# PEER selection over 64 of the 256 rank pairs, a bf16 look-up of key numbers, and the gathered row stream begun inside selection

## The chip, the cores and the metric

The kernel runs on one core of a Trainium2 chip. The metric is the device time of one execution in microseconds; less is better. Engines are PE (TensorE, matrix products; its weight loads are shown as PEld), DVE (VectorE), ACT (ScalarE), POOL (GpSimd) and SP (SyncE, which here only issues DMAs).

## What is computed

One inference step through two trunk layers for 128 context tokens and 512 latent tokens of width 1024: layer 0 with a gated linear recurrence, layer 1 with windowed attention. Behind either comes PEER, a retrieval over 128 x 128 single-neuron experts, which is what the change touches:

```python
s1, i1 = lax.top_k(s[:, :, 0], 16)            # s: token, head (8), half (2), key (128)
s2, i2 = lax.top_k(s[:, :, 1], 16)
cand = (s1[..., :, None] + s2[..., None, :]).reshape(T, 8, 256)
cidx = (i1[..., :, None] * 128 + i2[..., None, :]).reshape(T, 8, 256)
best, pos = lax.top_k(cand, 16)
eidx = jnp.take_along_axis(cidx, pos, axis=-1)
gate = jax.nn.softmax(best, axis=-1)
hb = gelu(einsum('tkd,td->tk', u[eidx], x))    # k: 8 heads x 16 experts
y = einsum('tk,tkd->td', gate * hb, v[eidx])
```

## The kernel before, in words

`peer` (line 1387) does one layer's PEER in four stages, one block of the five engines' programs after the other. T = 640 tokens are NT = 5 tiles of 128.

1. `peer_scores`: norm, queries, scores against the keys; per tile, head and half the 16 best values and key numbers, into `vals` and `idxs` (fp32).
2. `peer_select`: DVE's loop over the five tiles (a *round* each, t = 0 to 4). It adds all 16 x 16 pairs of a head's two lists (line 908), finds the 16 best (MAX8, FIND_INDEX8, MATCH_REPLACE8, lines 913 to 923), splits each position into two ranks (929 to 932) and looks the key numbers up by an equality mask against 0..15 (935), a product with the key numbers (940) and a sum over 16 (945), all in fp32. Behind them stand the softmax's tail (947 to 951), the expert numbers `sidx` (954) and weights `sgate` (957). PE transposes a round's three rows (893) ahead of the last early tile of a round, after waiting for `rows`; ACT copies them to `picks` (870). ACT also does the softmax's exponential (868) behind the second tile of a round; DVE waits for it.
   - Beside this run *early hidden tiles* (class `EarlyHidden`): SP loads 128 experts' u vectors (0.5 MB, two buffers), ACT makes their bf16 high half (752), POOL the low half (756, here "a low"), PE 24 bf16 products (792) for the 384 tokens that are done densely, ACT a gelu (768) and a store. The order on ACT is gelu of tile m-1, then high half of tile m+1. Layer 0 has 10 tiles ahead of the rounds and 6 per round, layer 1 has 8 and 8.
   - In layer 0 the next layer's modulation is worked out too (class `Modulation`, twelve pieces): SP loads 2 MB, PE 16 row matmul records (83), ACT copies the row (95), PE makes columns of it (89) and DVE adds a bias (100). Pieces 0 and 1 come first; in PE's round t pieces 2t+2 and 2t+3 stand ahead of its first and second tile. DVE's adds for them stand at the end of its round t. Piece n's column matmuls wait for `colr` >= n + 1; `colr` starts at 2 and each add of DVE raises it by one.
3. `peer_gates`: DVE builds one-hot masks of 16 tokens at a time (24 units) in bf16 (1079 to 1084), PE multiplies them to a dense table of gates, ACT copies it out; early hidden tiles go on (36). Here also begins the *sparse part* (class `SparseRows`): for the other 256 tokens (two tiles of 128) the u and v rows of the chosen experts are gathered one expert per token and step: 256 steps with u (a dot product with x, line 1005) and 256 with v (a scaled sum, 1017). POOL issues the indirect DMAs (991; 128 rows of 4 KB, 0.52 MB each) into a ring of NR = 8 row buffers; gather n waits until DVE has done step n - 8. In this stage the 8 first gathers are issued, and 64 steps are done from the third unit on.
4. `peer_experts`: 128 tiles of 128 experts. The first ones still need their hidden products (52 in layer 0, 44 in layer 1, the rest were early tiles); every tile is multiplied by its gates on DVE (1357) and with the tile of v on PE (1264, twelve matmul records). DVE does the remaining sparse steps between the tiles, 9 parts of time reckoned to a tile with hidden products, 5 to one without; POOL issues their gathers as the ring allows.

## Time and profile before

| | us |
|---|---|
| median of three runs | 4738.79 |
| lowest, highest | 4733.55, 4744.90 |
| the profiled execution, its span | 4742.51, 4740.70 |

| engine | busy us | share |
|---|---|---|
| PE | 4022.3 | 85% |
| DVE | 3167.6 | 67% |
| POOL | 1802.5 | 38% |
| ACT | 947.4 | 20% |

The DMA queues moved 1086.71 MB in the span, 536.94 MB of it by POOL's gathers. Stretches of the two layers' PEER stages, in us of the span: selection 1076 to 1338 and 3236 to 3485, gates 1339 to 1620 and 3485 to 3770, experts 1620 to 2584 and 3770 to 4721. Busy shares are means over stages that have different limits, so they are read by stretch. In the rows, "idle before" or a bracket names what the engine waited for in front of an operation; DMA share is the mean busy share of the 16 DMA engines, and PEclk the granted clock of PE as a share of full speed. Lines are those of the kernel before.

### The profile page before, as it was taken

The numbers are of one execution on the slowest core, as the hardware profiler recorded it, in microseconds if no ns is written. First come the engines' busy times: TensorE is split into PE (matmuls) and PEld (weight loads), VectorE is DVE, ScalarE is ACT, GpSimd is POOL, SyncE is SP. The second block draws the span as 40 slices with busy tenths as digits, with TensorE's granted clock in tenths as the row PEclk, the third lists the DMA queues.
The fourth block names the chain that finished last, engine by engine and source line by source line (L and its number), as shares of the span: only waits on it lengthen the run. The fifth ranks groups of instructions, "written<-read, shape, count | busy, mean of one in ns | idle before, by whom it ended". The sixth has DMA issues, their size and how long they took to land. (4 is left out here: it accounts for less than half of the span.)

```text
span 4740.7 us, 53729 instructions
## 1 busy us (share of the span) xinstructions
PE 4022.3 (85%) x18234; PEld 2300.0 (49%) x18234; DVE 3167.6 (67%) x5799; ACT 947.4 (20%) x1311; POOL 1802.5 (38%) x1188
## 2 busy tenths in 40 slices
PE   6998984997877799998898967897878799979898
PEld 2666663553445444443344555464445444433333
DVE  1455556366979777786665667267969777776665
ACT  1101100112345311110000245112445411100000
POOL 0000000003467677665562000003567577766552
PEclk7999996998989899998999989999988899989999
DMA  7111100115578899999996100113468899999996
GB/s 268 34 39 38 37 28 24 49 45 204 214 259 326 323 401 398 397 395 386 386 394 235 36 10 0 56 57 96 147 233 330 305 398 401 401 390 392 387 392 259
DMA packets 394670, 1086.71 MB, mean 229 GB/s; under 512 B 33664, under 2 KB 178304, under 8 KB 387968
## 3 DMA queue, kind: packets, MB, share of 16 engines
q0 software_dynamic: 147456, 536.94, 29.1%
q1 hardware_dynamic: 220544, 465.76, 28.0%
q10 hardware_dynamic: 26496, 81.80, 4.5%
q8 instruction: 96, 1.57, 0.1%
q14 instruction: 78, 0.64, 0.0%
HBM read 998.65 MB, written 85.72 MB: 229 GB/s over the span
## 5 line engine op out<-in xcount | busy, mean ns | idle before, releaser
L1264 PE MATMUL ex_ps_p<-ex_vst_p,ex_gh_p 128*128 128x512 f32 x3072 | 1382.3, 608 | 118.4 <-DMA ex_vst_p<-in_v 118.4
L1264 PEld LDWEIGHTS ex_ps_p<-ex_vst_p,ex_gh_p 128*128 128x128 f32 x3072 | 595.8, 196 | 849.4 <-issue 741.3
L756 POOL TENSOR_TENSOR eh_ulo_sl_p<-eh_ust_sl_p,eh_uhi_sl_p 128x1024 bf16<-128x1024 f32 x88 | 233.8, 2661 | 2035.1 <-ACT eh_uhi_sl_p L752 2035.1
L991 POOL DMA_INDIRECT sp_rows_p<-in_u,sidx_p x512 | 724.8, 1416 | 319.0 <-DVE sp_rows_p L1005 165.8
L991 POOL DMA_INDIRECT sp_rows_p<-in_v,sidx_p x512 | 655.9, 1281 | 432.1 <-DVE ex_acc_p L1017 305.5
L1005 DVE SCALAR_TENSOR_TENSOR sp_rows_p<-sp_rows_p,xs_p 128x1024 f32<-128x1024 f32 x512 | 684.4, 1374 | 69.4 <-DMA sp_rows_p<-in_u,sidx_p 61.2
L1017 DVE SCALAR_TENSOR_TENSOR ex_acc_p<-sp_rows_p,sp_gsp_p,ex_acc_p 128x1024 f32<-128x1024 f32 x512 | 643.7, 1283 | 49.6 <-DMA sp_rows_p<-in_v,sidx_p 15.0
L343 PE MATMUL rec_psA<-rec_hT,rec_wst 128*128 128x128 f32 (+1 forms) x1024 | 310.7, 451 | 50.8 <-DMA rec_wst<-in_rec_w_in 41.8
L792 PE MATMUL eh_psH_sl_p<-h_hi_p,eh_uhi_sl_p 128*128 128x384 bf16 x704 | 237.6, 337 | 78.2 <-POOL eh_ulo_sl_p L756 78.1
L792 PE MATMUL ex_ps_p<-h_hi_p,ex_uhi_p 128*128 128x384 bf16 x768 | 255.6, 333 | 56.7 <-DVE ex_ulo_p L1345 56.6
L628 PE MATMUL ps_psA_p<-ps_hT_p,ps_wst_p 128*128 128x128 f32 (+1 forms) x1024 | 287.3, 440 | 16.3 <-ACTq L168 16.3
L1357 DVE TENSOR_TENSOR ex_gh_p<-ex_est_p,ex_gst_p 128x384 f32<-128x384 f32 x160 | 89.2, 557 | 283.5 <-DMA ex_est_p<-hidden 183.7
L792 PE MATMUL ex_ps_p<-h_lo_p,ex_uhi_p 128*128 128x384 bf16 x768 | 255.5, 333 | 0.0
L792 PE MATMUL ex_ps_p<-h_hi_p,ex_ulo_p 128*128 128x384 bf16 x768 | 255.1, 332 | 0.0
L792 PE MATMUL eh_psH_sl_p<-h_hi_p,eh_ulo_sl_p 128*128 128x384 bf16 x704 | 236.8, 336 | 0.0
L792 PE MATMUL eh_psH_sl_p<-h_lo_p,eh_uhi_sl_p 128*128 128x384 bf16 x704 | 236.5, 336 | 0.0
L1100 PE MATMUL gt_ps_p<-gt_ohh_p,gt_oh_p 128*128 128x128 bf16 x768 | 120.1, 251 | 129.1 <-DVEq L1085 118.7
L1345 DVE TENSOR_TENSOR ex_ulo_p<-ex_ust_p,ex_uhi_p 128x1024 bf16<-128x1024 f32 x96 | 117.7, 1226 | 156.9 <-ACT ex_uhi_p L1301 147.9
L756 POOL TENSOR_TENSOR eh_ulo_gt_p<-eh_ust_gt_p,eh_uhi_gt_p 128x1024 bf16<-128x1024 f32 x72 | 187.8, 2616 | 90.3 <-ACT eh_uhi_gt_p L752 89.7
L628 PEld LDWEIGHTS ps_psA_p<-ps_hT_p,ps_wst_p 128*128 128x128 f32 x1024 | 155.0, 194 | 128.4 <-issue 125.4
L343 PEld LDWEIGHTS rec_psA<-rec_hT,rec_wst 128*128 128x128 f32 x1024 | 152.1, 199 | 129.1 <-issue 119.8
L1140 ACT ACTIVATE gt_gs_p<-gt_ps_p 128x1024 f32<-128x1024 f32 x96 | 181.0, 1991 | 152.0 <-PE gt_ps_p L1101 151.9
(242 smaller groups left out, 5822.8 us busy)
## 6 DMA issues: line engine op xcount, KB each, us to landing
ex_vst_p<-in_v SPq DMA_DIRECT2D x256, 512.0 KB
gates<-gt_gs_p ACTq DMA_DIRECT2D x24, 2048.0 KB
ex_ust_p<-in_uT SPq DMA_DIRECT2D x96, 512.0 KB
ex_gst_p<-gates SPq DMA_DIRECT2D x64, 768.0 KB
eh_ust_sl_p<-in_uT SPq DMA_DIRECT2D x88, 512.0 KB
eh_ust_gt_p<-in_uT SPq DMA_DIRECT2D x72, 512.0 KB
ex_est_p<-hidden SPq DMA_DIRECT2D x40, 768.0 KB
ada_wst<-in_ada_w SPq DMA_DIRECT2D x12, 2048.0 KB
```

Source lines behind the costliest of these rows:

```text
L343: last = nc.tensor.matmul(out, lhs, rhs, start=(k == 0), stop=(k == KD - 1))
L628: last = nc.tensor.matmul(psA[s % 2][:, col], wst[s][:, k, :], hT[:, k, tok], start=(k == 0), stop=(k == KD - 1))
L756: self.nc.gpsimd.tensor_tensor(self.u_lo[s][:], self.ust[s][:], self.u_hi[s][:], ALU.subtract).then_inc(self.ul, 1)
L792: last = nc.tensor.matmul(ps[:], a[:, k, :], b[:, k, :], start=(m == 0), stop=(m == len(prods) - 1))
L991: pool.indirect_dma_start(out=self.rows[n % self.NR][:], out_offset=None, in_=src, in_offset=bass.IndirectOffsetOnAxis(ap=self.sidx[:, b, ...
L1005: nc.vector.scalar_tensor_tensor(row[:], row[:], 1.0, self.xs[:, b, :], op0=ALU.mult, op1=ALU.mult, accum_out=self.hsp[:, b, k:k + 1]).the ...
L1017: nc.vector.scalar_tensor_tensor(to[:], row[:], self.gsp[:, b, k:k + 1], to[:], op0=ALU.mult, op1=ALU.add).then_inc(self.row_used, 1)
L1100: nc.tensor.matmul(o, oh1[r][:, at, :, e], ohh[r][:, at, :, e], start=True, stop=False)
L1140: nc.scalar.activation(gs[b % 2][:, :, TE * q:TE * q + TE].rearrange("p j t -> p t j"), ps[(4 * b + q) % 3][:], ACT.Copy).then_inc(ev, 1)
L1264: last = nc.tensor.matmul(psO[b][:, BANK * x:BANK * x + BANK], gh[q][:, P * b:P * b + P], vst[q][:, BANK * x:BANK * x + BANK], start=start ...
L1345: nc.vector.tensor_tensor(u_lo[n % 2][:], ust[n % 2][:], u_hi[n % 2][:], ALU.subtract).then_inc(ul, 1)
L1357: nc.vector.tensor_tensor(gh[q][:].rearrange("p (b t) -> p b t", t=TB), src.rearrange("p (b t) -> p b t", t=TB), gst[g % 2][:, :, q, :], A ...
```

## The change

- Candidates are only the 64 pairs of ranks that the blocks of `PAIRS` cover (rank pairs outside them can't be among the 16 best, since more than 16 pairs stand ahead of each), laid out as 16 + 24 + 16 + 8 values a head. MAX8, FIND_INDEX8 and MATCH_REPLACE8 work on 64 values in place of 256.
- A position is turned into its two ranks by arithmetic (`places`), since the layout is no longer 16 x 16.
- The look-up is in bf16 (key numbers are below 128): one equality operation and one product for both halves, 4096 elements each, then sums by halving, the last into the fp32 `row`. `idxs` is bf16 from `peer_scores` on.
- `SparseRows` is set up ahead of selection. POOL issues the 8 first gathers behind the lows of round 0, and behind the lows of each of rounds 1 to 4 ten more, in one block; DVE does ten dots in each of these rounds, three behind `top`, three behind `places` and four at the round's end: 40 in all. The gates stage does dots 40 to 103 from its first unit on, the experts stage the rest.
- DVE's loop over the rounds is written out, and its adds for modulation pieces 2t and 2t+1 stand in round t behind `look_up`; the last two stand behind the rounds.
- Of the blocks, gates and experts keep what else they did. PE's, ACT's and SP's programs of selection are unchanged.

```diff
+PAIRS = ((0, 0, 1, 16), (16, 1, 3, 8), (40, 4, 4, 4), (56, 8, 8, 1))
+NPAIR = 64
...
         def _(pool):
-            eh.loop_pool(pool, tiles)
+            eh.start_pool(pool)
+            for m in range(before + per):
+                eh.take_low(pool, m, m % 2)
+            pool.wait_ge(rows, 1)
+            for d in range(sparse.NR):
+                sparse.gather(pool, d)
+            for t in range(1, NT):
+                for x in range(per):
+                    eh.take_low(pool, before + per * t + x, x % 2)
+                for d in dots_of(t):
+                    sparse.gather(pool, sparse.NR + d)
...
+        def dots_of(t):
+            done = lambda n: dots * max(0, n - 1) // (NT - 1)
+            return range(done(t), done(t + 1))
...
+            def some(t, part):
+                of = dots_of(t)
+                for d in of[len(of) * part // 3:len(of) * (part + 1) // 3]:
+                    sparse.step(dve, d)
+
+            def candidates(t):
+                first, second = vals[:, t, 0:PH, :], vals[:, t, PH:2 * PH, :]
+                for at, a, na, nb in PAIRS:
+                    form = [P, PH, na, nb]
+                    nc.vector.tensor_tensor(cand[:, :, at:at + na * nb].rearrange("p h (a b) -> p h a b", b=nb),
+                                            first[:, :, a:a + na].unsqueeze(3).to_broadcast(form),
+                                            second[:, :, 0:nb].unsqueeze(2).to_broadcast(form), ALU.add)
...
+            def look_up(t):
+                nc.vector.tensor_tensor(eq[:].rearrange("p j (k w) -> p j k w", w=W),
+                                        ab[:].unsqueeze(2).to_broadcast([P, 2, TK, W]),
+                                        count[:].unsqueeze(1).to_broadcast([P, 2, TK, W]), ALU.is_equal)
+                dve.drain()
+                e4 = eq[:].rearrange("p j (k h s x) -> p (j k h) s x", h=PH, x=2, s=TK // 2)
+                nc.vector.tensor_tensor(e4, e4, pairidx[:].rearrange("p j k h x -> p (j k h) x").unsqueeze(2)
+                                        .to_broadcast([P, 2 * TK * PH, TK // 2, 2]), ALU.mult)
+                dve.drain()
+                n = TK * W // 2
+                while n > W:
+                    nc.vector.tensor_tensor(eq[:, :, 0:n], eq[:, :, 0:n], eq[:, :, n:2 * n], ALU.add)
+                    dve.drain()
+                    n //= 2
+                dve.wait_ge(trs, t + 1)
+                nc.vector.tensor_tensor(row[:, 0:2, :], eq[:, :, 0:n], eq[:, :, n:2 * n], ALU.add)
...
+            for t in range(NT):
+                candidates(t)
+                top(t)
+                some(t, 0)
+                places(t)
+                some(t, 1)
+                look_up(t)
+                if mod:
+                    for s in range(2):
+                        mod.dve(dve, 2 * t + s, s)
                 dve.wait_ge(ex_out, t + 1)
...
+                some(t, 2)
...
@@ peer_gates
-            done = lambda n: first_dots * max(0, n - 2) // (NU - 2)
+            done = lambda n: start_dots + (first_dots - start_dots) * n // NU
...
@@ peer
-    first_dots = 64
+    select_dots, first_dots = 40, 104
```

## Rows read from the trace of the kernel before

**Rows 1.** busy time of each engine by stretch; PEclk, DMA share, GB/s end the row
```profile
1076.00:1338.00 262.00, 209.16 (x1263) 113.32 (x1263) 187.06 (x422) 85.99 (x113) 107.52 (x40) 0.92 0.56 207
1339.00:1620.00 281.00, 206.63 (x1632) 141.74 (x1632) 256.34 (x226) 142.48 (x120) 203.92 (x108) 0.88 0.86 318
1620.00:2104.00 484.00, 464.03 (x1846) 234.77 (x1847) 381.71 (x544) 78.36 (x106) 330.20 (x243) 0.99 1.03 394
2104.00:2584.00 480.00, 426.44 (x947) 185.54 (x946) 302.71 (x286) 2.05 (x2) 253.28 (x198) 0.94 0.97 364
3236.00:3485.00 249.00, 199.31 (x1167) 114.16 (x1167) 190.86 (x448) 92.31 (x117) 126.29 (x48) 0.95 0.45 139
...
3770.00:4191.00 421.00, 398.42 (x1560) 199.87 (x1560) 334.04 (x500) 66.30 (x90) 292.46 (x215) 0.97 1.03 395
4191.00:4721.00 530.00, 468.84 (x1032) 204.11 (x1032) 340.94 (x321) 0.00 (x0) 286.70 (x226) 0.94 0.99 370
```

**Rows 2.** timeline of PE, and a piece of the chain that ended last
```profile
4144.78 2.74 PE L1264 MATMUL ex_ps_p<-ex_vst_p,ex_gh_p 128*128 128x512 f32 x6
...
4148.39 4.07 PE ex_ps_p L792 x24
```

**Rows 3.** timeline of ACT, copies ending a round; DVE's last operation in selection
```profile
3441.88 0.49 ACT L870 ACTIVATE picks_p<-sl_ps_p 128x384 f32 x1 [4.49 <-PE sl_ps_p L893]
...
3478.32 0.49 ACT L870 ACTIVATE picks_p<-sl_ps_p 128x384 f32 x1 [2.97 <-PE sl_ps_p L893]
...
3451.62 0.23 DVE L957 COPY sgate_p<-sl_row_p 128x128 f32 x1 [0.19 <-issue]
```

**Rows 4.** timeline of POOL: low halves at round ends, layers 0 and 1
```profile
1258.87 3.85 POOL L756 TENSOR_TENSOR eh_ulo_sl_p<-eh_ust_sl_p,eh_uhi_sl_p 128x1024 bf16<-128x1024 f32 x1 [3.72 <-ACT eh_uhi_sl_p L752]
...
1292.94 2.30 POOL L756 TENSOR_TENSOR eh_ulo_sl_p<-eh_ust_sl_p,eh_uhi_sl_p 128x1024 bf16<-128x1024 f32 x1 [1.62 <-ACT eh_uhi_sl_p L752]
1298.80 3.60 POOL L756 TENSOR_TENSOR eh_ulo_sl_p<-eh_ust_sl_p,eh_uhi_sl_p 128x1024 bf16<-128x1024 f32 x1 [3.55 <-ACT eh_uhi_sl_p L752]
...
3462.98 2.13 POOL L756 TENSOR_TENSOR eh_ulo_sl_p<-eh_ust_sl_p,eh_uhi_sl_p 128x1024 bf16<-128x1024 f32 x1 [2.66 <-ACT eh_uhi_sl_p L752]
...
3471.61 2.13 POOL L756 TENSOR_TENSOR eh_ulo_sl_p<-eh_ust_sl_p,eh_uhi_sl_p 128x1024 bf16<-128x1024 f32 x1 [2.67 <-ACT eh_uhi_sl_p L752]
```

**Rows 5.** groups of DVE by line, selection as it is
```profile
L940 DVE TENSOR_TENSOR sl_eq_p<-sl_eq_p,sl_it_p 128x2048 f32<-128x2048 f32 x20 | 62.6, 3170 | 0.8
...
L908 DVE TENSOR_TENSOR sl_cand_p<-sl_vt_p 128x2048 f32<-128x2048 f32 x10 | 22.9, 2292 | 0.8
```

**Rows 6.** timeline of DVE: MAX8 of 128 and 256; a bf16 line, min/median/max
```profile
1072.00 1.06 DVE L700 MAX8 ps_v_p<-ps_sc_p 128x8 f32<-128x128 f32 x5
...
1099.36 2.72 DVE L913 MAX8 sl_best_p<-sl_cand_p 128x8 f32<-128x256 f32 x8
...
L1081 DVE TENSOR_TENSOR gt_oh_p<-gt_pk_p,gt_keyrow_p x48: 1209/1212/3154, 1342.0 to 3742.2; 128x2048 bf16<-128x2048 bf16 x48
```

**Rows 7.** gathers' line, min/median/max; timeline of POOL in the expert stage
```profile
L991 POOL DMA_INDIRECT sp_rows_p<-in_u,sidx_p x512: 934/1325/1992, 1339.4 to 4134.8; - x171
...
1635.76 1.98 POOL L991 DMA_INDIRECT sp_rows_p<-in_u,sidx_p  x1 [0.30 <-issue]
...
1647.76 1.98 POOL L991 DMA_INDIRECT sp_rows_p<-in_u,sidx_p  x1 [0.30 <-issue]
```

**Rows 8.** timeline of DVE: dots beside them; three dots in the chain
```profile
1635.71 1.22 DVE L1005 SCALAR_TENSOR_TENSOR sp_rows_p<-sp_rows_p,xs_p 128x1024 f32<-128x1024 f32 x1
...
1654.35 1.23 DVE L1005 SCALAR_TENSOR_TENSOR sp_rows_p<-sp_rows_p,xs_p 128x1024 f32<-128x1024 f32 x1 [0.16 <-DMA sp_rows_p<-in_u,sidx_p]
...
3957.10 3.44 DVE sp_rows_p L1005 x6
```

**Rows 9.** timeline of PE: columns and first tile of layer 0's last round
```profile
1303.11 1.05 PE L89 MATMUL ada_psc_p<-strips,ada_rows_p 128*128 128x2 f32 x8 [0.72 <-ACT ada_rows_p L95]
1304.03 0.32 PE L792 MATMUL eh_psH_sl_p<-h_hi_p,eh_uhi_sl_p 128*128 128x384 bf16 x1
```

More of the change, by code:

```diff
@@ L793, in hidden_products, with peer_select @@
     return last
-def peer_select(nc, cst, vals, idxs, picks, sidx, sgate, early, before, per, tag, ada=None):
+PAIRS = ((0, 0, 1, 16), (16, 1, 3, 8), (40, 4, 4, 4), (56, 8, 8, 1))
+NPAIR = 64
+def peer_select(nc, cst, vals, idxs, picks, early, before, per, sparse, dots, tag, ada=None):
     W = PH * TK
@@ L804, in peer_select @@
         sem = lambda n: nc.alloc_semaphore(n + tag)
[L805 to L806 removed]
+        cand, cand2 = sb("sl_cand", [P, PH, NPAIR]), sb("sl_cand2", [P, PH, NPAIR])
         best, pos = sb("sl_best", [P, PH, TK]), sb("sl_pos", [P, PH, TK], U32)
[L808 to L810 removed]
+        shifted = sb("sl_shifted", [P, 2, W], U32)
+        rank, start, start2 = sb("sl_rank", [P, W]), sb("sl_start", [P, W]), sb("sl_start2", [P, W])
+        ab = sb("sl_ab", [P, 2, W], BF16)
+        count = sb("sl_count", [P, TK, W], BF16)
+        pairidx = sb("sl_pairidx", [P, 2, TK, PH, 2], BF16)
+        eq = sb("sl_eq", [P, 2, TK * W], BF16)
         ex = sb("sl_ex", [P, W])
@@ L926, in _, with places @@
                 dve.drain().then_inc(ex_in, 1)
-                pf = pos[:].rearrange("p h k -> p (h k)")
-                nc.vector.tensor_scalar(half[:, 0, :], pf, 4, None, ALU.logical_shift_right)
-                nc.vector.tensor_scalar(half[:, 1, :], pf, 15, None, ALU.bitwise_and)
+            def places(t):
+                p = pos[:].rearrange("p h k -> p (h k)")
+                for j in range(2):
+                    nc.vector.tensor_scalar(shifted[:, j, :], p, 3 - j, None, ALU.logical_shift_right)
@@ L931, in _ @@
                 dve.drain()
-                nc.vector.tensor_copy(halff[:], half[:])
+                nc.vector.tensor_scalar(rank[:], shifted[:, 0, :], -1.0, 0.0, ALU.add, ALU.max)
                 dve.drain()
-                for j in range(2):
-                    nc.vector.tensor_tensor(eq[j][:], halff[:, j, :].unsqueeze(2).to_broadcast([P, W, TK]),
-                                            cst.iota[:, 0:TK].unsqueeze(1).to_broadcast([P, W, TK]), ALU.is_equal)
+                nc.vector.scalar_tensor_tensor(rank[:], shifted[:, 1, :], -6.0, rank[:], op0=ALU.add, op1=ALU.max)
@@ L1026, with peer_gates @@
 GATE_TILES = 3
-def peer_gates(nc, cst, picks, gates, early, sparse, first_dots, tag):
+def peer_gates(nc, cst, picks, gates, early, sparse, start_dots, first_dots, tag):
     TB, TU, TI, TE, RING, SPAN = 32, 16, 2, 8, 3, 6
```

90 lines of the change are left out of this document (39 added, 51 removed).

## The prediction, made before the change was built or run

> **What bounds the kernel now.** I read the stretches first [rows 1], then in each stretch the waits. Each of the two PEER layers has four stages; three matter here, and each has another limit.
>
> *Experts* (1620 to 2584 us, 3770 to 4721 us). The 16 DMA engines are busy over their whole time (share 1.03 and 0.97 to 0.99) at 394 GB/s in the first part and 364 to 370 in the second, PE is busy 95% and 88% [rows 1]. So DMA is the bound, and PE is close behind: twelve fp32 matmuls a tile, six of which take 2.74 us, the last record's own length of 0.59 among it, so 0.43 apart, and for tiles with hidden products 24 bf16 ones in 4.07 us, which is 0.16 apart and 3.9 a tile [rows 2]. A tile costs PE 5.2 us, one with hidden products 9.1 us. *Gates* (1339 to 1620, and much the same in layer 1): DVE is the bound, 256 of 281 us busy [rows 1]. *Selection* (262 and 249 us) is bound by neither DMA (share 0.56 and 0.45) nor a single engine [rows 1]. In the last round of layer 1 DVE is done at 3451.6 and the round still takes 36.4 us (3441.88 to 3478.32) [rows 3], and DVE's own work for a round is 38; five such rounds and eight first tiles are nearly the stage's 249 us. What paces it is the loop of the early hidden tiles: PE ends a tile, ACT takes gelu and the high half, POOL the low half (2.13 us), PE the next. It gives a pair of low halves in 8.6 us (3462.98 to 3471.61) [rows 4]. In layer 0 a round has six tiles and two pieces of the next layer's modulation, and takes 39.9 us (1258.87 to 1298.80) [rows 4].
>
> **What the faster selection arithmetic gives.** Per token tile, old: DVE is busy 187 and 191 us over five tiles [rows 1], 38 a tile, among it two multiplications of 3.2 us and the sum of candidates, 2.3 [rows 5]. New, from the nearest rows: eight MAX8 on 256 values take 2.72 us, five on 128 values 1.06, so 0.33 and 0.20 apart [rows 6] and some 0.14 at 64; with FIND and REPLACE worked out in the same way top() is about 7.6 us, candidates 1.4. places() is 13 operations on 128 values, each about the length of a MAX8 on as many (0.28, some 0.20 apart), and eight drains: 3.4. look_up(): the two 4096-element bf16 operations go by the gates' 2048-element bf16 line, 1.21 us at its median [rows 6], so 2.3 each; the halving sums 1.2 + 0.6 + 0.3 + 0.3; with drains 7.2. Together some 20 us with the softmax's tail, 17 to 18 less per tile. The upper end of look_up() is one element per cycle, as in the fp32 row of 2292 ns for 2048 [rows 5]: 13 us.
>
> These 17 us are not on the path: the last round of layer 1 shows what the stage does with DVE away, 36.4 us [rows 3], 1.5 below DVE's own 38. What comes besides is that low halves which overlap DVE's fp32 two-input operations took 3.60 and 3.85 us where others take 2.13 [rows 4]. I take 5 us off per layer for both, of 0 to 8.
>
> **What the moved gathers cost in selection.** POOL's program becomes: the lows of a round, then 8 gathers (after round 0) or 10 (after rounds 1 to 4) in one block, then the lows of the next round. Behind a waiting gather stand all further lows, behind these PE's hidden products, and behind these ACT's gelu and copies. A gather's price: shortest, median and longest record are 0.93, 1.33 and 1.99 us, and 0.30 stands between two of them, so they start 1.24, 1.63 or 2.3 us apart [rows 7]. DVE has small operations and a few dots beside a block; I take 1.45 us, nearer the short end, so 14.5 us for ten (12.4 to 20).
>
> The Trainium skill (SBUF — State Buffer, section "Who interferes with whom") says that a DVE instruction with two SBUF inputs holds up GpSimd's reads but not its writes, and infers that writing descriptors isn't held up. By it every gather would cost 1.24 us, and the total would come out some 14 us below mine. The rows speak against it: the gather at 1635.76, beside a dot with two inputs at 1635.71, took 1.98 us [rows 7, 8].
>
> *Layer 1.* After the last low of a round the next one begins 2.7 us later [rows 4], so a block of ten delays the loop by 14.5 - 2.7 = 11.8 us, and the first block (8 x 1.45 = 11.6) by 8.9. Three blocks between rounds and the first: 3 x 11.8 + 8.9 = 44. The fifth stands at the end: the last low ends about when the last picks copy begins (3478.3) [rows 3], and the stage ends 7 to 8 us later (3485) [rows 1]; it will be 16: +8. With -5: **+47 us**. DVE is no limit: its round of 20 + 10 dots x 1.15 = 33 us fits into the 48 us that POOL now takes.
>
> *Layer 0.* Here the order of DVE matters. In round t PE's modulation piece 2t+2 waits (colr) for the add of piece 2t, which stood at the end of DVE's round t-1 and now stands in round t behind look_up(t). DVE's round t can only begin when round t-1 has done its ten dots. The ring holds 8 rows, the last gathered in the block before; dots 9 and 10 wait for the block behind the lows of round t-1. Let B be the end of these lows. Chain from B: issue 1.45, landing 4.6 (the gather of 1647.76 to 1649.74 brings the row that a dot uses at 1654.35 after a wait [rows 7, 8]; I allow 3 to 7), second landing 1.45, dot 1.2: 8.7. Then candidates and top 9.0, three dots 3.45 [rows 8], places 3.4, three dots 3.45, look_up 7.2, add 0.2: 35.4. PE's columns, until the next tile starts (0.9 behind their start, and 0.3 of waiting): 36.6. Now that tile starts 8.8 us behind B (B = 1295.2, the modulation's columns at 1303.11, the tile at 1304.03) [rows 4, 9]. So each of rounds 2, 3, 4 is 27.8 us longer: 83. Round 1 follows the first block, with no dot left over and candidates and top done beforehand: first landing 6.0, three dots 4.1, places 3.4, dots 3.45, look_up and add 7.4, columns 1.2: 25.5 - 8.8 = 16.7. End of stage +8 as above, the 5 us off, and 4 us, an estimate from the clock of this stage (0.92, against 0.99 where PE doesn't wait [rows 1]), for PE after such pauses. Sum, rounded, **+107 us**.
>
> **Gates.** 64 dots as before, spread over 24 units in place of 22; the 8 first gathers are gone from POOL. DVE's work is the same, some of its bf16 operations are stretched, the longest to 3154 ns against a median of 1212 [rows 6], so -3 us a layer (-8 to +3): **-6**.
>
> **Experts.** 40 gathers of 0.52 MB less per layer: 21 MB, 5.7% of the 365 MB that layer 0's stage moves (484 us at 394 and 480 at 364 GB/s). All of it at 395 GB/s would be 53 us a layer. But steps go by PE's pace, 9 for tiles with hidden products against 5. Of the 128 tiles 52 (layer 0) and 44 (layer 1) have hidden products. The first part now takes 484/52 = 9.3 and 421/44 = 9.6 us a tile [rows 1]; PE needs 9.1: -11 and -20. The second, 480/76 and 530/84 = 6.3 us, has 5.4% fewer bytes, so 5.97 (PE's floor 5.2): -26 and -29. Together **-86** (-60 to -106).
>
> **Sum.** 107 + 47 - 6 - 86 = +62. The profiled execution took 4742.5 us (span 4740.7 and 1.8 around it), 3.7 above the median of the three runs, 4738.8. So 4804 against the former and about **4801 us** against the latter, +1.3%.
>
> **Rivals.**
> (1) The wait for the modulation's add costs nothing, because DVE gets there earlier than I read from the order. Then layer 0 pays blocks only: low of the next tile ready at B + 16.6, against 8.8: 3 x 7.8 + 4.8 + 8 - 5 = 31. Total -14: 4725, the side of faster. For it: the wait is nowhere in the trace of before; against it: the order of the instructions in the diff. It decides where the chain from B falls under 16.6 us; 0.10, and 0.06 for a mild form near no change.
> (2) The experts give much less, since PE is 95% busy: -40 in place of -86, 4847. For it the first part's 9.3 against 9.1; against it the second part, where PE is busy 88% at a DMA share of 0.97 to 0.99 [rows 1]. 0.13.
> (3) The bf16 look-up does not run at two elements a cycle, so that the new arithmetic isn't what it says: 5.8 us more in each of four rounds of layer 0, 4824. For it the innermost count of 2 in its broadcast; against it the gates' line, which has that same pattern [rows 6]. 0.09.
> (4) Gathers cost 1.24 us each, because nothing on DVE holds up their descriptors: in layer 1 three blocks lose 2.1 us, the first 1.7 and the last 2, 10 in all, layer 0 some 4: 4787. 0.17. Or 2.0 us, towards the longest records, with DVE and the modulation's loads in the way: some 5.5 more for each of five blocks in layer 1, and some 1.5 in each chain of layer 0: 4835. 0.10.
> The short form of (4) is what the rule of the Trainium skill cited above would give (SBUF — State Buffer, "Who interferes with whom").
>
> My forecast's own case has 0.35.
>
> The range reaches from the mild form of (1) to (2): 4750 to 4850. A measurement can tell 0.2%, some 9.5 us. Faster by that 0.11, within it 0.07, slower 0.82.
>
> **What would show it.** Layer 0's picks copies (ACT) some 66 us apart in place of 40, layer 1's some 48 in place of 36 to 38; PE waiting in front of the modulation's column matmuls for DVE, 20 us and more, three times, some 16 once; gathers in blocks of ten on POOL, and in DVE's waits the ninth and tenth dot of a round waiting for their rows; DVE's select operations 20 us a tile; the expert stages 37 and 49 us shorter at an unchanged DMA share. I am wrong if layer 0's rounds stay under 55 us, or if the expert stages give over 60 us each.

## The result, and the profile after

| | us | ratio to before, 95% interval |
|---|---|---|
| before, median of 4 runs | 4741.5 | |
| the changed kernel, median of 4 runs | 4860.6 (4855.7 to 4864.5) | 1.0255 (1.0240 to 1.0271) |
| its profiled span | 4862.4 | |

The change makes the kernel 2.55% slower. I had forecast slower, by 1.3%, with 4850 as the end of my range: the sign was right, the time lies outside. The stage lengths say at once where. They are measured from the first low half of selection to the first operation of the gates on DVE, to the first low half of the expert stage, to the first write of the output. The times between picks copies are those of the five rounds.

| us | layer 0: selection | gates | experts | layer 1: selection | gates | experts |
|---|---|---|---|---|---|---|
| before | 257.9 | 283.9 | 961.2 | 237.7 | 285.8 | 952.9 |
| changed | 412.9 | 283.0 | 925.7 | 286.7 | 282.0 | 907.6 |
| difference | +155.0 | -0.9 | -35.5 | +49.0 | -3.8 | -45.3 |
| predicted | +107 | -6 (both) | -37 | +47 | | -49 |

One term of six is wrong, layer 0's selection. First the stretches of the changed kernel, in the columns of [rows 1]: selection and both parts of the experts in layer 0, then the same of layer 1.

```profile
1076.00:1497.00 421.00, 214.84 (x1263) 117.20 (x1263) 173.59 (x578) 85.95 (x113) 134.23 (x88) 0.76 0.50 188
...
1776.00:2258.00 482.00, 475.73 (x1878) 241.29 (x1879) 373.97 (x498) 77.12 (x106) 313.58 (x233) 0.99 1.02 389
2258.00:2716.00 458.00, 411.40 (x950) 182.59 (x949) 272.29 (x269) 3.61 (x5) 217.75 (x167) 0.95 0.93 343
3369.00:3655.00 286.00, 208.02 (x1167) 116.30 (x1167) 189.78 (x531) 91.63 (x117) 164.71 (x96) 0.88 0.60 206
...
3922.00:4322.00 400.00, 380.67 (x1527) 193.67 (x1525) 302.66 (x434) 65.89 (x90) 260.49 (x189) 0.98 1.01 387
4322.00:4842.00 520.00, 471.38 (x1072) 205.70 (x1070) 324.25 (x307) 0.49 (x1) 270.13 (x212) 0.96 0.98 365
```

Against [rows 1], DMA still runs at 1.02 and 389 GB/s in the first part of the experts; these stages are shorter because they move less (345 MB in layer 0's, 365 before). In selection of layer 0 the granted clock of PE is 0.76 where it was 0.92, with the same 1263 matmuls in 421 us that were in 262: PE stands still. The copies that end a round, from ACT's timeline, two neighbours of each layer:

```profile
1240.60 0.49 ACT L891 ACTIVATE picks_p<-sl_ps_p 128x384 f32 x1 [3.05 <-PE sl_ps_p L914]
...
1319.02 0.49 ACT L891 ACTIVATE picks_p<-sl_ps_p 128x384 f32 x1 [3.05 <-PE sl_ps_p L914]
...
3588.20 0.49 ACT L891 ACTIVATE picks_p<-sl_ps_p 128x384 f32 x1 [4.29 <-PE sl_ps_p L914]
...
3636.54 0.49 ACT L891 ACTIVATE picks_p<-sl_ps_p 128x384 f32 x1 [4.29 <-PE sl_ps_p L914]
```

78.4 us from one to the next in layer 0 (40 before, 66 forecast), 48.3 in layer 1 (36 before [rows 3], 48 forecast). What PE waits for in layer 0's selection (total, times, longest), and the longest wait in PE's timeline:

```profile
PE ada_psc_p L89 <- DVE modT L100: 140.4, 4, 39.4
...
PE eh_psH_sl_p L792 <- POOL eh_ulo_sl_p L756: 18.9, 14, 2.4
```

```profile
1324.39 1.92 PE L83 MATMUL ada_psr_p<-ada_wst_p,cond 128*32 128x512 f32 x16 [1.61 <-DMA ada_wst_p<-in_ada_w]
1365.74 1.84 PE L89 MATMUL ada_psc_p<-strips,ada_rows_p 128*128 128x2 f32 x8 [39.43 <-DVE modT L100]
```

The predicted wait is there, four times: the columns of a modulation piece wait for DVE's add of the piece before. I had written "20 us and more, three times, some 16 once"; it is 25.5 once and 36.5 to 39.4 three times. The other waits of PE are small or no news (for the modulation's loads 30.4 us, 20.5 of them once ahead of the rounds, as 22.3 before the change), so nearly the whole surplus lies in the chain from the end of a round's low halves (B) to the adds. Here is that chain for one round. POOL:

```profile
1316.04 2.12 POOL L756 TENSOR_TENSOR eh_ulo_sl_p<-eh_ust_sl_p,eh_uhi_sl_p 128x1024 bf16<-128x1024 f32 x1 [1.62 <-ACT eh_uhi_sl_p L752]
1318.31 0.95 POOL L1056 DMA_INDIRECT sp_rows_p<-in_u,sidx_p  x1
1319.58 0.94 POOL L1056 DMA_INDIRECT sp_rows_p<-in_u,sidx_p  x1 [0.31 <-issue]
...
1328.57 0.94 POOL L1056 DMA_INDIRECT sp_rows_p<-in_u,sidx_p  x1 [0.60 <-issue]
1334.30 1.01 POOL L1056 DMA_INDIRECT sp_rows_p<-in_u,sidx_p  x1 [4.79 <-DVE sp_rows_p L1070]
1335.32 4.20 POOL L756 TENSOR_TENSOR eh_ulo_sl_p<-eh_ust_sl_p,eh_uhi_sl_p 128x1024 bf16<-128x1024 f32 x2
```

B is 1316.04 + 2.12 = 1318.16. The gathers take 0.94 us and start 1.24 apart, but the tenth waits 4.8 us for a dot to free its row. Then DVE:

```profile
1326.99 1.29 DVE L1070 SCALAR_TENSOR_TENSOR sp_rows_p<-sp_rows_p,xs_p 128x1024 f32<-128x1024 f32 x1 [23.25 <-DMA sp_rows_p<-in_u,sidx_p]
...
1332.79 1.22 DVE L1070 SCALAR_TENSOR_TENSOR sp_rows_p<-sp_rows_p,xs_p 128x1024 f32<-128x1024 f32 x1 [4.50 <-DMA sp_rows_p<-in_u,sidx_p]
...
1333.94 0.89 DVE L929 TENSOR_TENSOR sl_cand_p<-vals_p 128x128 f32<-128x128 f32 x4
1334.75 5.13 DVE L933 COPY sl_pairidx_p<-idxs_p 128x256 bf16<-128x256 bf16 x2
1339.96 1.11 DVE L939 MAX8 sl_best_p<-sl_cand_p 128x8 f32<-128x64 f32 x8
...
1347.57 1.22 DVE L1070 SCALAR_TENSOR_TENSOR sp_rows_p<-sp_rows_p,xs_p 128x1024 f32<-128x1024 f32 x1
...
1365.43 0.23 DVE L100 TENSOR_TENSOR modT<-ada_psc_p,ada_bias_p 128x8 f32<-128x8 f32 x2
```

| from B on, us | predicted | measured |
|---|---|---|
| ninth dot starts | 6.05 | 8.8 |
| tenth dot starts after it | 1.45 | 5.8 |
| its own length | 1.2 | 1.2 |
| candidates and top | 9.0 | 13.6 |
| dots, places, dots | 10.3 | 10.2 |
| look_up and add | 7.4 | 7.9 |
| sum | 35.4 | 47.5 |

So 12 us a round: 7.1 of them before the tenth dot is done, 4.6 in two bf16 copies. One of the two is held and the other is not, by the shortest, median and longest record of the line (in ns):

```profile
L933 DVE COPY sl_pairidx_p<-idxs_p x2: 281/2606/4932, 1334.8 to 1339.6; 128x256 bf16<-128x256 bf16 x2
```

The same stands in the two neighbouring rounds (4.94 us at 1256.07 and at 1413.43). In layer 1 the same two copies take

```profile
3548.03 0.49 DVE L933 COPY sl_pairidx_p<-idxs_p 128x256 bf16<-128x256 bf16 x2
```

What lies beside the late landing, from the issues of the modulation's loads and the DMA queues between 1318 and 1336 us (packets, MB, share of 16 engines):

```profile
L75 SPq DMA_DIRECT2D ada_wst_p<-in_ada_w x2: 333/333/333, 1315.2 to 1318.9; - x2
...
DMA to landing us min/median/max: 14.6/14.6/14.6
...
q1 hardware_dynamic: 418, 4.47, 60.0%
q0 software_dynamic: 706, 2.61, 36.6%
```

Two pieces of 2 MB are issued at 1315 and 1319, just when the ninth and tenth row are fetched, and the queue that carries them (with one 0.5 MB load of u vectors) takes more of the DMA engines than the gathers do. Layer 1, which has no such loads, points the same way: in its rounds 1 to 3 the first row of the block is used 5.2 to 6.1 us behind B and the next 2.2 to 2.9 behind that. That is the suspicion; these traces alone don't show that one causes the other.

### The profile page after: what moved, and what is told of

It reads as the page before. It is cut to its first block and busy times, and to the rows that moved or that the text cites. A ratio compares the mean times of both kernels' runs of the same rounds, so it can differ in the third digit from the quotient of the medians.

```text
span 4862.4 us, 53609 instructions
## 1 busy us (share of the span) xinstructions
PE 4016.9 (83%) x18234; PEld 2304.9 (47%) x18234; DVE 3059.9 (63%) x5921; ACT 945.5 (19%) x1311; POOL 1751.1 (36%) x1188
## 5 line engine op out<-in xcount | busy, mean ns | idle before, releaser
L1322 PE MATMUL ex_ps_p<-ex_vst_p,ex_gh_p 128*128 128x512 f32 x3072 | 1367.2, 603 | 89.4 <-DMA ex_vst_p<-in_v 89.4
L756 POOL TENSOR_TENSOR eh_ulo_sl_p<-eh_ust_sl_p,eh_uhi_sl_p 128x1024 bf16<-128x1024 f32 x88 | 202.6, 2311 | 2138.7 <-ACT eh_uhi_sl_p L752 2138.6
L1070 DVE SCALAR_TENSOR_TENSOR sp_rows_p<-sp_rows_p,xs_p 128x1024 f32<-128x1024 f32 x512 | 702.5, 1410 | 240.7 <-DMA sp_rows_p<-in_u,sidx_p 207.6
L1056 POOL DMA_INDIRECT sp_rows_p<-in_u,sidx_p x512 | 699.2, 1366 | 302.0 <-DVE sp_rows_p L1070 161.2
```

The lines of the kernel that those rows point to most:

```text
L756: self.nc.gpsimd.tensor_tensor(self.u_lo[s][:], self.ust[s][:], self.u_hi[s][:], ALU.subtract).then_inc(self.ul, 1)
L1056: pool.indirect_dma_start(out=self.rows[n % self.NR][:], out_offset=None, in_=src, in_offset=bass.IndirectOffsetOnAxis(ap=self.sidx[:, b, ...
L1070: nc.vector.scalar_tensor_tensor(row[:], row[:], 1.0, self.xs[:, b, :], op0=ALU.mult, op1=ALU.mult, accum_out=self.hsp[:, b, k:k + 1]).the ...
L1322: last = nc.tensor.matmul(psO[b][:, BANK * x:BANK * x + BANK], gh[q][:, P * b:P * b + P], vst[q][:, BANK * x:BANK * x + BANK], start=start ...
```

## The experiments

My theory on the result: layer 0 loses in a loop (DVE's adds stand behind its whole round, and the round behind POOL's block), as predicted, and the loop is 12 us longer than I summed because (a) the modulation's loads delay the landing of the ninth and tenth row and (b) POOL's low halves hold the copies. Rivals: the new arithmetic itself is slow; the adds' place alone, or the block alone, is the cause; landing is late for a reason of the gathers' own. All kernels below are the changed kernel with the edit shown, and ratios are to the kernel before. Their stage lengths stand in one table at the end of this section; each comes from one profiled execution, and how far two such profiles of the same program can differ is said below the table.

**The adds earlier.** The adds of the next two pieces move right behind the write of rows(t), where nothing of the dots of the third part stands before them.

```diff
-                    for s in range(2):
-                        mod.dve(dve, 2 * t + s, s)
                 dve.wait_ge(ex_out, t + 1)
...
+                    for s in range(2):
+                        mod.dve(dve, 2 * t + 2 + s, s)
                 some(t, 2)
```

> The adds of modulation pieces 2t+2 and 2t+3 go back behind DVE's rows(t), ahead of the round's last four dots; pieces 0 and 1 stay in round 0. All else is the changed kernel (4861 us, layer 0's selection 413 us from first low to the gates' first DVE operation, 258 before). Theory (the adds stand behind a chain of dots, candidates, top and look_up that starts at the gathers): PE no longer waits 39 us for DVE in front of the column matmuls; what is left of a round is POOL's block (17 us until the tenth gather, which waits for a dot) and perhaps some us of waiting for rows at the last tile: rounds of about 53 us in place of 78.5, layer 0's selection about 310, in all 4745 to 4770 us. Rival (POOL's block alone makes the rounds long, the adds only wait along): rounds stay near 78 us and the time near 4860.

Measured: 4748.6 us, 1.0002 (0.9992 to 1.0013). PE's waits in layer 0's selection:

```profile
PE eh_psH_sl_p L792 <- POOL eh_ulo_sl_p L756: 36.1, 17, 6.3
...
PE sl_ps_p L914 <- DVEq L1020: 12.7, 2, 6.3
```

The time is where the theory expected it, and no wait for the modulation's add is left; rounds take 44 to 57 us. This one move takes the profiled span from 4862.4 to 4754.2 us, 105 of these 108 in layer 0's selection. What is late next is POOL, which now owns the largest wait. Experts keep their gain, so this kernel shows the bare exchange: selection +50 and +52, experts -42 and -45.

**Fewer dots.** 32 in place of 40, so that each round has 8, as many as the ring has rows.

```diff
-    select_dots, first_dots = 40, 104
+    select_dots, first_dots = 32, 96
```

> 32 in place of 40 dots in selection: eight a round, which the ring of eight rows holds, so that no dot of a round waits for the block behind that round's lows; gates still do 64, the experts 8 more per layer. Theory (the ninth and tenth dot tie DVE to POOL's block): layer 0's rounds fall from 78.5 to 42 to 46 us though the adds stand where they are, its selection to about 275 us; layer 1's selection from 287 to about 267; the experts give back some 16 us for both layers. In all about 4715 us. Rival (the cost goes with the number of gathers in selection): a fifth of the loss goes, 4830 to 4840 us.

Measured: 4812.3 us, 1.0132 (1.0115 to 1.0149); rounds of 62 us, PE waits 24 us for the adds in place of 39. Both expectations miss. With 8 dots a round still uses rows that were gathered in the block behind the previous round's lows; the first dot of round t waits for B just as the ninth of round t-1 did. DVE, with B = 1296.26:

```profile
1304.66 1.22 DVE L1070 SCALAR_TENSOR_TENSOR sp_rows_p<-sp_rows_p,xs_p 128x1024 f32<-128x1024 f32 x1 [8.25 <-DMA sp_rows_p<-in_u,sidx_p]
...
1310.32 1.22 DVE L1070 SCALAR_TENSOR_TENSOR sp_rows_p<-sp_rows_p,xs_p 128x1024 f32<-128x1024 f32 x1 [4.43 <-DMA sp_rows_p<-in_u,sidx_p]
```

Both late landings are still there, 8.4 and 5.7 us. What drops out of the chain is candidates and top (13.6) and three dots (3.5), and places, now beside a low half, takes 5.3 in place of 3.3: from B to the adds 31.8 us in place of 47.5. It gets shorter and doesn't open. A ring of 8 rows gives slack of 8 dots only if the gathers are issued as soon as rows are free, and here they stand in a block.

**No dots in selection.** The new arithmetic and the first 8 gathers stay.

```diff
-    select_dots, first_dots = 40, 104
+    select_dots, first_dots = 0, 64
```

> No dots in selection (0, then 64 in the gates); the new arithmetic and the eight first gathers behind round 0 stay. Theory (selection's arithmetic isn't on the path, 5 us a layer at most): layer 0's selection about 256 us, layer 1's 240, gates and experts as before the change: 4725 to 4740 us in all, within 0.3% of the kernel before. Rival (DVE's 17 us less per tile come through): 4570 to 4600 us.

Measured: 4725.9 us, 0.9959 (0.9946 to 0.9971). The time is in the theory's range. Together with the 8 first gathers, which stay in selection, the new arithmetic is a small gain, 1.0 and 5.6 us in the selections and 2 and 4 in the gates. Round 1, which follows those gathers, is 2.4 and 7.4 us longer than before, so the arithmetic alone gives some 3 and 13. It takes 59 us off DVE's busy time in layer 0's selection (187 to 129), and almost nothing off the time, since DVE wasn't the pace there. The rival "the arithmetic is slow" falls.

**Gathers interleaved.** Two behind each of the first five low halves of a round, adds where the change has them.

```diff
                 for x in range(per):
                     eh.take_low(pool, before + per * t + x, x % 2)
-                for d in dots_of(t):
-                    sparse.gather(pool, sparse.NR + d)
+                    for d in of[len(of) * x // 5:len(of) * (x + 1) // 5] if x < 5 else ():
+                        sparse.gather(pool, sparse.NR + d)
```

> The ten gathers of a round stand two behind each of its first five lows in place of one block behind the last; adds and dots as in the changed kernel. Theory (the block behind the lows is what the ninth and tenth dot wait for, and what holds POOL): dots nine and ten get their rows a round's length earlier, so DVE's adds are ready in time; layer 0's rounds about 42 us, its selection about 265; layer 1's selection about 248 in place of 287, since the gaps between lows (1.7 to 2.7 us) take up most of two gathers (2.5 us): in all about 4675 us, below the kernel before. Rival (the place of the adds in DVE's order costs by itself): PE still waits in front of the column matmuls, rounds of 60 us and more, 4760 us and more.

Measured: 4762.8 us, 1.0033 (1.0020 to 1.0045). The theory, 4675 us, misses; the rival has the time, though its rounds of 60 us and more are only the first, 66. In rounds 2 to 4 no dot waits for a block any more, and they are 54 us; PE still waits for the add, as the rival said:

```profile
PE ada_psc_p L89 <- DVE modT L100: 55.9, 4, 26.8
```

DVE's round, from the exponential that ACT takes in it to the next adds, is 42 to 43 us long, and PE is ready for them 32 to 34 us after the exponential. In layer 1 round 1 takes 58.5 us and the others 46 to 47, 6 to 11 more than before. POOL's timeline shows why:

```profile
3402.68 1.76 POOL L1057 DMA_INDIRECT sp_rows_p<-in_u,sidx_p  x1
3404.74 1.97 POOL L1057 DMA_INDIRECT sp_rows_p<-in_u,sidx_p  x1 [0.30 <-issue]
3406.73 3.37 POOL L756 TENSOR_TENSOR eh_ulo_sl_p<-eh_ust_sl_p,eh_uhi_sl_p 128x1024 bf16<-128x1024 f32 x1
3410.24 2.82 POOL L1057 DMA_INDIRECT sp_rows_p<-in_u,sidx_p  x1 [0.15 <-issue]
```

These gathers take 1.76 to 2.82 us in place of 0.94 (of the 48 in this stage 22 take 1.66 or more, in the changed kernel 2), and the low half between them 3.37 in place of 2.13, with DVE's two-input operations beside them. Interleaving spreads the gathers' cost and doesn't remove it.

**Light loads.** Tests (a). Only the first eighth of each modulation piece is loaded in the rounds; the rest of it is left out.

```diff
-                        mod.sp(sp, 2 * t + 2 + x, x)
+                        n = 2 * t + 2 + x
+                        sp.wait_ge(mod.rowp, n + 1)
+                        sp.dma_start(mod.wst[x][:, 0:1, :], mod.ada_w[n][:, 0:1, :]).then_inc(mod.w_in[x], 16)
```

> The changed kernel with the modulation's loads made light: in the first layer's selection rounds only the first eighth of each of the ten ada_w pieces 2 to 11 is loaded (0.26 MB in place of 2.1 MB; this part of the computation, the next layer's modulation weights, is left out, all instructions of PE, DVE and ACT stay). Theory (two pieces of 2 MB fill the DMA engines when the ninth and tenth row are fetched, so the ninth dot starts 8.8 us behind the end of a round's lows and the tenth 5.8 us after it, where I had 6.0 and 1.45): the ninth dot at about +5.5, the tenth 2 to 3 behind it, six to seven us off each of three rounds, rounds of about 72 us in place of 78.5, the first selection about 390 us in place of 413, the whole about 4838 us. Rival (the rows land late for another reason, the gathers' own issue): rounds stay at 78, the whole at 4861 us.

Measured: 4816.6 us, 1.0153 (1.0135 to 1.0171); rounds of 68.4 us, selection 376.5. The lows at the end of the same round and the start of the next, and DVE's two dots and the copies:

```profile
1293.76 2.13 POOL L756 TENSOR_TENSOR eh_ulo_sl_p<-eh_ust_sl_p,eh_uhi_sl_p 128x1024 bf16<-128x1024 f32 x1 [1.62 <-ACT eh_uhi_sl_p L752]
...
1308.90 2.13 POOL L756 TENSOR_TENSOR eh_ulo_sl_p<-eh_ust_sl_p,eh_uhi_sl_p 128x1024 bf16<-128x1024 f32 x1
...
1302.24 1.28 DVE L1072 SCALAR_TENSOR_TENSOR sp_rows_p<-sp_rows_p,xs_p 128x1024 f32<-128x1024 f32 x1 [20.77 <-DMA sp_rows_p<-in_u,sidx_p]
...
1304.36 1.23 DVE L1072 SCALAR_TENSOR_TENSOR sp_rows_p<-sp_rows_p,xs_p 128x1024 f32<-128x1024 f32 x1 [0.83 <-DMA sp_rows_p<-in_u,sidx_p]
...
1306.32 0.49 DVE L935 COPY sl_pairidx_p<-idxs_p 128x256 bf16<-128x256 bf16 x2
```

The ninth dot is at B + 6.35 (B = 1295.89), the tenth 2.1 behind it: the landing was late because of the loads. The rival (late for a reason of the gathers' own) falls. The gain of 10 us a round is more than the 6 to 7 that I expected, since the copies come down from 5.13 to 0.49 us as well. They now run ahead of the next low halves (the first at 1308.90) and not beside them. From B to the adds it is now 37.6 us, against 35.4 forecast: what is left is 0.3 and 0.7 in the two landings, 0.8 in candidates and top (0.49 of it the copies, which my sum didn't have) and 0.4 in the rest.

**Candidates early.** Tests (b): the copies leave the chain, the loads stay.

```diff
+                if t + 1 < NT:
+                    candidates(t + 1)
                 dve.wait_ge(ex_out, t + 1)
```

> The changed kernel with candidates(t+1) moved up on DVE, from the start of round t+1 to the wait for the softmax's exponential in round t. Theory (the two copies of pairidx take 5.1 us behind the ninth and tenth dot because POOL's two low halves run beside them, and 0.5 us elsewhere): the copies leave the chain from the end of the lows to the modulation's adds, 5 to 6 us off each of three rounds, rounds of about 73 us in place of 78.5, the whole about 4845 us. Rival (whatever stands behind the tenth dot is held up by the low halves just as much, the first MAX8 or the dots): rounds stay at 77 to 79, the whole at 4856 to 4864 us.

Measured: 4842.3 us, 1.0198 (1.0169 to 1.0228), near the 4845 expected; rounds of 72 us, 73 expected. DVE, then POOL, in the same round:

```profile
1321.46 1.22 DVE L1072 SCALAR_TENSOR_TENSOR sp_rows_p<-sp_rows_p,xs_p 128x1024 f32<-128x1024 f32 x1 [23.21 <-DMA sp_rows_p<-in_u,sidx_p]
...
1327.07 1.22 DVE L1072 SCALAR_TENSOR_TENSOR sp_rows_p<-sp_rows_p,xs_p 128x1024 f32<-128x1024 f32 x1 [4.38 <-DMA sp_rows_p<-in_u,sidx_p]
...
1332.68 1.11 DVE L946 MAX8 sl_best_p<-sl_cand_p 128x8 f32<-128x64 f32 x8
...
1320.31 0.94 POOL L1058 DMA_INDIRECT sp_rows_p<-in_u,sidx_p  x1 [0.31 <-issue]
1321.55 1.94 POOL L1058 DMA_INDIRECT sp_rows_p<-in_u,sidx_p  x1 [0.30 <-issue]
...
1329.52 2.14 POOL L756 TENSOR_TENSOR eh_ulo_sl_p<-eh_ust_sl_p,eh_uhi_sl_p 128x1024 bf16<-128x1024 f32 x1
```

The dots are as late as before (5.6 us apart), the first MAX8 follows at once, and the second, at 1332.68, runs at its usual 1.11 us in the middle of the two low halves (4.21 from 1329.52). So the low halves hold the copies and not whatever stands there. The two copies take 0.49 us in their new place.

**Both.** The last two edits at once.

> Both edits at once: the modulation's loads made light (only the first eighth of ada_w pieces 2 to 11 is loaded in the rounds, so that part of the computation is left out) and candidates(t+1) moved up. If the late landing and the held copies together are what my sum for a round lacked (8.8 and 5.8 for 6.0 and 1.45, 5.1 for 0.5), the rounds come down to 66 or 67 us, the value that I had predicted, and the whole to about 4820 us. If the two are one and the same delay seen twice, the gain is that of the larger alone: rounds of 72 us, the whole 4838 us.

Measured: 4819.6 us, 1.0152 (1.0134 to 1.0169), rounds of 68.2 us, those of the light loads alone (68.4). Neither branch has both numbers: the whole time is the first one's, the rounds lie between the two. What decides is the comparison with the light loads: moving candidates gives 6.8 us a round where the loads are heavy and 0.2 where they are light, so (a) and (b) don't add up. The late landing pushes the copies into the low halves; without it they escape. The loads are at the root of 10 of the 12 us, 4.6 of them by way of the copies.

**Adds and gathers.** The first and the fourth edit together.

> The modulation's adds of the next two pieces moved right behind rows(t), and the gathers of a round issued two behind each of its first five low halves in place of a block. Theory (the first layer's cost is a loop of two parts, adds behind the whole of DVE's round and lows behind the block of gathers; each alone was undone before and left rounds of 44 to 57 and of 54 us): with both undone the first layer's rounds are 44 to 47 us, its selection about 280 us, the second layer's about 275 us, the whole 4705 to 4725 us. Rival (POOL still pays for every gather, in whatever place, and loses in selection what the expert stages give): rounds of 50 us, the whole 4735 to 4755 us.

Measured: 4715.7 us, 0.9934 (0.9920 to 0.9948), as the theory expected: faster than the kernel before and, by 0.25% with intervals that just meet, than its arithmetic alone. Selection in layer 0, its experts, and the same of layer 1; then PE's largest wait in layer 0's selection:

```profile
1084.00:1374.00 290.00, 222.34 (x1263) 117.95 (x1263) 190.48 (x565) 85.24 (x113) 155.23 (x88) 0.89 0.74 270
...
1655.00:2571.00 916.00, 876.74 (x2792) 416.38 (x2793) 637.08 (x750) 77.96 (x107) 534.04 (x400) 0.98 0.99 375
3233.00:3505.00 272.00, 206.32 (x1167) 115.24 (x1167) 195.68 (x523) 91.26 (x116) 179.81 (x96) 0.94 0.66 216
...
3789.00:4701.00 912.00, 852.61 (x2596) 399.50 (x2597) 628.30 (x741) 67.02 (x91) 531.82 (x400) 0.97 0.99 373
```

```profile
PE eh_psH_sl_p L792 <- POOL eh_ulo_sl_p L756: 37.2, 18, 4.9
```

The loop is open; of its 155 us 31 are left in layer 0, and 34 of 49 in layer 1. That remainder is POOL's time.

**Four variants of it.** With candidates(t+1) early as above; with the gathers in groups of three and four behind the second, fourth and sixth low half; with 20 dots in place of 40; and the first two together.

```diff
-                    for d in of[len(of) * x // 5:len(of) * (x + 1) // 5] if x < 5 else ():
+                    for d in of[len(of) * (x // 2) // 3:len(of) * (x // 2 + 1) // 3] if x in (1, 3, 5) else ():
```

> The kernel with the adds moved and the gathers interleaved (4715.7 us, 0.9934), and candidates(t+1) moved up into the wait for the exponential as well. If DVE's chain to rows(t) still sets the first layer's rounds of 44 to 53 us, 2 us of candidates off each round make the whole 4705 to 4710 us; if POOL's lows and gathers set them, as the 37 us of PE's waits for low halves in that stage suggest, it stays at 4713 to 4718 us.

> As the kernel with adds moved and gathers interleaved, but the gathers stand three and four together behind the second, fourth and sixth low half of a round in place of two behind each of the first five. If the loop PE, ACT, POOL runs over pairs of tiles, so that a gap behind a pair hides more of them, 4700 to 4710 us; if a low half waits for what stands before it wherever that is, the same 4712 to 4720 us.

> As the kernel with adds moved and gathers interleaved, with 20 dots a layer in selection in place of 40 (first_dots 84 in place of 104). Theory: a gather in selection costs what it gives in the expert stages, so nothing is gained by more of them: between 40 dots (0.9934) and none (0.9959, with only the new arithmetic) lies a flat optimum, 4705 to 4720 us. Rival: interleaved gathers are nearly free, so half of them loses half of the 85 us that the expert stages gained, less what selection gains: 4728 us or more.

> The three moves together: adds behind rows(t), gathers three and four together behind the second, fourth and sixth low half, candidates(t+1) in the wait for the exponential. Alone on top of the first two moves the third gave 13 us (4702.9) and the grouping 11 us (4704.6). If they are two causes (DVE's chain and POOL's order) 4690 to 4695 us; if both only take the same first layer's waits for low halves, 4699 to 4706 us.

| us | median | ratio, 95% interval |
|---|---|---|
| candidates early | 4702.9 | 0.9919 (0.9904 to 0.9933) |
| gathers in groups | 4704.6 | 0.9916 (0.9901 to 0.9932) |
| 20 dots | 4710.7 | 0.9935 (0.9921 to 0.9949) |
| candidates early and groups | 4701.3 | 0.9916 (0.9901 to 0.9932) |

Two expectations hold in full (groups 4700 to 4710, 20 dots 4705 to 4720) and the last in its second branch (4699 to 4706); candidates early came out 2 us below its faster branch. The first two shorten layer 0's selection from 289 to 278 us each, and both together leave it there. Their ratios differ from 0.9934 by less than the two intervals allow to tell apart, so a gain in the whole time isn't shown for either. 20 dots cost selection 15 and 29 us less than 40, and the experts get 22 and 16 less: an even trade, 0.9935 against 0.9934. The best of these kernels are 0.8% faster than the one before.

| us | layer 0: selection, experts | layer 1: selection, experts |
|---|---|---|
| before | 257.9, 961.2 | 237.7, 952.9 |
| changed | 412.9, 925.7 | 286.7, 907.6 |
| adds earlier | 308.3, 919.1 | 289.7, 908.1 |
| 32 dots | 359.3, 932.3 | 276.3, 920.9 |
| no dots | 256.9, 959.3 | 232.1, 953.0 |
| interleaved | 327.6, 918.2 | 275.5, 911.5 |
| light loads | 376.5, 924.5 | 278.6, 911.8 |
| candidates early | 394.4, 926.0 | 286.7, 908.7 |
| light loads, candidates early | 379.7, 922.8 | 284.0, 911.6 |
| adds earlier, interleaved | 289.3, 916.4 | 271.6, 912.7 |
| the same, candidates early | 278.1, 921.7 | 271.8, 907.8 |
| the same, groups | 277.8, 918.8 | 265.6, 914.6 |
| the same, 20 dots | 274.3, 938.7 | 242.5, 928.6 |
| the same, candidates early and groups | 278.4, 924.8 | 267.0, 907.6 |

Layer 1's selection is the same program in the changed kernel, with the adds earlier and with the light loads (which feed it other values), and its length is 286.7, 289.7 and 278.6. So a difference of under some 11 us between two rows isn't shown by these lengths; the 1.0 and 5.6 us of the arithmetic are rough, and the 11 us of candidates early and of groups lie at the edge.

## Why the prediction was wrong in size and right in sign

**What bounds each stage** held. Selection wasn't bound by DVE: without dots the stage gains 1.0 us in layer 0 from 59 us less of DVE's work (187 to 129 busy), and 5.6 in layer 1. I gave 5 to each; the time ahead of the first picks copy, free of gathers, is 4.5 and 8.1 us shorter in the changed kernel.

**Layer 1, +49.0 for +47.** Its rounds together are 44.9 us longer, by the blocks; I had 44. The time before the first picks copy is 8.1 shorter and the end of the stage 12.2 longer, where I had -5 and +8. The sum is right in part by luck: gathers started 1.24 us apart, not 1.45, so the blocks should have cost less, and other waits that I did not price made up for it; the end of the stage and its start miss by 4 and 3 us with opposite signs; and the same program gave +52.0 and +40.9 in two other profiles.

**Experts, -35.5 and -45.3 for -37 and -49**, right to 4 us, at an unchanged DMA share. The way of working it out, bytes where DMA is the bound and PE's pace where the tiles have hidden products, can be used again. Rival (2), the experts giving much less, is refuted.

**Gates, -0.9 and -3.8 for -6**: right.

**Layer 0's selection, +155.0 for +107: the step that failed.** The mechanism is the predicted one. It decides: with the adds moved, 105 of the 155 are gone, and rival (1), by which that wait costs nothing, is refuted. Mis-sized is the chain from B to the adds, 47.5 us and not 35.4. The terms.
- *Landing, 6.05 taken and 8.8 measured, second landing 1.45 and 5.8.* I took the 4.6 us of a gather in the expert stage [rows 7, 8] as the price of a landing here, allowed 3 to 7, and didn't ask what else the DMA queues carry at that moment. The same program issues two 2 MB loads just there. I had even named "the modulation's loads in the way" in rival (4), at 1.5 us a chain. With the loads light it is 6.35 and 2.1.
- *Candidates and top, 9.0 taken and 13.6 measured.* It had no term for the two copies. The arithmetic itself was right (top 7.6, look_up 7.6: both bf16 operations at 2.29 us, so rival (3) falls too); two small copies of 0.49 us took 5.13. I had listed POOL's low halves as victims of DVE [rows 4] and never DVE's operations as victims of POOL.
- *Round 1, 16.7 taken and 24.6 measured*, by late landings at the start of the ring: its first row is used 10.0 us behind B and the next two 4.6 and 3.5 behind the one before, and with light loads the round is 4.5 us shorter.
- *End of the stage, 8 taken and 13.3 measured.* The last gather starts at

```profile
1487.60 0.93 POOL L1056 DMA_INDIRECT sp_rows_p<-in_u,sidx_p  x1 [0.31 <-issue]
```

and the gates begin 8.5 us after it ends. Before the change they began 7.3 us after the start of the last picks copy; I let that time run beside the block, and it comes after it.

The three full rounds are 122 us longer in place of 83. Of these 38 us 32 are the round itself, 78.5 where my terms give 67.7 (the chain 12.1 longer, the part of PE behind it 1.3 shorter), and 6 come from comparing with 39.9 us each time, where the three rounds of before took 38.6, 39.9 and 35.4. Round 1 is 8 more than I had, the end 5, the start 0.5: 52, less the 4 that I had set apart for PE's clock and that these lengths contain, is the 48 missing. The granted clock of the stage fell to 0.76 from 0.92, further than I had thought, but the matmuls take 215 us there, 6 more than before, so it costs little.

**The price of a gather** (rival 4): 1.24 us apart in a block beside an idle DVE or one with single-input operations, and mostly beside dots too (14 of 17 such gathers in layer 1's blocks of the changed kernel took under 1.3 us). The Trainium skill (SBUF — State Buffer, "Who interferes with whom") would have it so beside every two-input operation; that did not hold. A gather that started 0.09 us behind a dot (candidates early, 1321.55) took 1.94 us, its neighbours 0.94, and the interleaved ones up to 2.82. What the page infers it for is the writing of descriptors; a gather also reads its expert numbers from `sidx`, and no run here tells which of the two was held. I was right to doubt it for the mixed case and wrong in applying a mixed price to a block. Had I taken 1.24 throughout I would have forecast less, and been further off.

**My range** ended at 4850 because its upper end was rival (2), the experts giving half. For layer 0's chain I had only the 1.5 us of rival (4): I bounded its landing by rows from a lighter neighbourhood and gave no case in which it is 12 us longer. The two additions that I missed both come from the same moment, and they add up over three rounds. My signs of being wrong, rounds under 55 us or experts giving over 60, also looked only to the faster side.

Of the 12 us in a round 2 don't come from the loads and are spread over four links, none above 0.8. What isn't settled: why layer 1's rounds are uneven (46.8, 53.0, 49.3, 48.3, and 45.2, 48.3, 48.3, 48.2 with the light loads, which leave layer 1's program as it is), and which waits stand in them beside the block.

## What to carry to other kernels

When a step moves from one end of an engine's round to the other, write down the loop it closes (here: POOL's block, landing, DVE's round, PE's next piece) and price each link at the moment at which it falls, with what the DMA queues and the port neighbours do just then, and not by its median elsewhere in the trace. A transfer issued earlier isn't free where its issue is on the pacing engine: here, with the adds in their early place, the 80 gathers cost, against the kernel without them, 109 us of selection as blocks (1.4 each) and 72 interleaved (0.9), and gave the expert stages 83 to 85 (1.0), so the gain is in the waits around the gathers, and not in having more of them. And when a change that looks large moves the time the wrong way, move one wait back alone before judging the idea: here one move of two adds took back the 2.55% (1.0255 to 1.0002).

## What the hardware showed that I had not expected

- Two DVE copies of bf16 data (128x256) took 0.49 us alone and 5.13 us beside two POOL tensor_tensor operations of 4.20 us, the first of them 4.93 in place of 0.28; the POOL operations kept their 2.13 us, and a MAX8 in the same place was not delayed at all. The Trainium skill (SBUF — State Buffer, "Who interferes with whom") lists copies among what can take the port pair that DVE and GpSimd share, and says that whichever issues first has the pair for its whole instruction and the other is fully blocked. The trace agrees that the copy was blocked, to 0.16 us behind the end of the second POOL operation. It doesn't show the order: the copy's record begins at 1334.75, inside that of a gather (1334.30 to 1335.31) and 0.57 us ahead of the first POOL operation.
- The rows of two gathers in sequence, issued 1.27 us apart, could be used 5.8 us apart with two 2 MB loads in flight (DMA share 1.00, 410 GB/s between 1328 and 1338 us), and 2.1 apart with these loads cut to an eighth.
- Gathers among DVE's two-input operations took up to 2.82 us, 0.93 to 0.96 beside MAX8 and FIND_INDEX8. It isn't a rule for each: one at 1327.03, beside the dot of 1326.99, took 0.94, and only the next was 0.3 us later than usual.
- After its pause of 39 us PE's matmuls of 384 columns start 0.32 us apart, where they started 0.16 apart before it: the granted clock from 1366 to 1372 us is 0.50, the lower of its two levels (1.2 GHz) and not 2.4. From 1320 to 1366 us, in which PE is busy for 5 of 46 us, its mean is 0.60, and from 1372 to 1390, busy again, 0.96.
